# Who issues the first transfers of an attention and mixture-of-experts kernel: one queue, or two

## Chip, cores and metric

The kernel runs on one core of a Trainium2 chip. The metric is the device time of one execution in microseconds (us), lower is better. Five engines take part: TensorE (PE, matmuls), VectorE (DVE), ScalarE (ACT), GpSimd (POOL) and SyncE (SP). Data come from device memory by DMA; a transfer is started by an instruction on one of the engines, and in the kernel before every transfer is started by SP.

## What is computed

Two layers over 256 rows of 1024 values in float32. Layer 0 is stick-breaking attention, layer 1 sliding-window attention with sinks, each followed by a mixture of 32 experts; a last norm ends it. What the change touches is the very first step, the norm and the V projection of layer 0:

```python
def rms_norm(x, g):
    y = xf * lax.rsqrt(jnp.mean(xf * xf, axis=-1, keepdims=True) + RMS_EPS)
    return y * g
...
qkv = rms_norm(h, a_norm[i]) @ a_w_qkv[i]
q, k, v = jnp.split(qkv, 3, axis=-1)
```

The product with the gain `g` is taken on the way in (x times g, then times the weights), and the factor of each row, the inverse root, is multiplied onto the result when it leaves TensorE's accumulators. So the first matmuls need x transposed, the gains and the weights, but not the norm.

## The kernel before

All weights, 416 MB of them for the experts, stream once from memory through `ring`, 12 slots of 2 MB each. SP works through its program in order: it waits until a slot is free (`freed`, counted up by POOL when PE is through with a slot), then issues the transfer of the next slot (`load`, L462). Layer 0's attention uses slots 0 to 7 for its eight weight blocks and slots 8 and 9 as scratch. The experts follow in four groups of 8 for each layer.

The start, by engine:

- SP issues, in this order: `par[:, 0:A_REST]` (identity matrix, 128 columns, and the norm gains, 40 columns, in one transfer of 84 KB, L464); then in three steps, for k = 0 to 1, 2 to 3 and 4 to 7 (`FIRST_BLOCKS`), the part of `xT` (x transposed, L468) and the same part of the first weight block (L470): 256 and 512 KB, 256 and 512 KB, 512 and 1024 KB. I call these parts xt0, w0, xt1, w1, xt2, w2. Then the second weight block (2048 KB), `h` (x by rows, 2 x 512 KB), the constants `tri` (256 KB) and the routers (380 KB), and the six other attention blocks.
- DVE waits for `const_in` (the gains) and `xt_in[i]`, multiplies xT by the gains into `xTa` (L797; 2, 2 and 4 instructions) and signals `gained`.
- PE first runs `WARM_START` = 4 matmuls on zeros (L1148), then waits for `gained` and for the part of the weights (`first_in[i]`, or `landed` for the last) and runs the V projection (L1152): 4, 4 and 8 matmuls for the three parts, and 16 for the second block.
- ACT writes one small zero (L620, which marks `y_act` for the expert stage), then waits for `h` and sums squares (L604). POOL makes the inverse root from that (L523, L526), DVE multiplies it onto the identity (`diag`, L801), and PE turns it into a row (L1175).

The lines on which the order of the start rests:

```python
sp_.dma_start(par[:, 0:A_REST], small_in[:, 0:A_REST]).then_inc(const_in, 16)
for i, (k0, k1) in enumerate(FIRST_BLOCKS):
    sp_.dma_start(flat_xt[:, r], x_t[:, r]).then_inc(xt_in[i], 16)
    sp_.dma_start(slot(A_AT[0])[:, r], w_a[0, :, r]).then_inc(...)
```

Of the kernel before, what the change touches and what calls it, by code (L numbers as in the profile page):

```python
# [28 lines left out]
P = 128  # L29
SEQ, D = 256, 1024  # L30
# [22 lines left out]
FIRST_BLOCKS = ((0, 2), (2, 4), (4, 8))  # L53
# [12 lines left out]
A_ID = 0  # L66
A_GAIN = A_ID + P
A_REST = A_GAIN + N_GAIN * KD
# [27 lines left out]
def bc(ap, axis, n):  # L96

    shape = list(ap.shape)
    assert shape[axis] == 1
    shape[axis] = n  # L100
    return ap.broadcast_to(shape)
# [78 lines left out]
def build(nc, x, x_t, small_in, w_a, w_moe0, w_b, w_moe1, final_norm, out):  # L180
    w_moe = (w_moe0, w_moe1)
    ctx = ExitStack()
    with ctx:
        def sb(name, shape, dt=F32):
            return ctx.enter_context(nc.sbuf_tensor(name, shape, dt))

        def sem(name):
            return ctx.enter_context(nc.semaphore(name))
# [3 lines left out]
        xT = sb("xT", [P, KD, SEQ])  # L192
        oT = sb("oT", [P, KD, SEQ])
        par = sb("par", [P, N_FIXED])
# [14 lines left out]
        ident = par[:, A_ID:A_ID + P]  # L209
# [85 lines left out]
        xt_in = [sem(f"xt_in{i}") for i in range(len(FIRST_BLOCKS))]  # L295
# [5 lines left out]
        freed = sem("freed")  # L301
        x_in = [sem(f"x_in{t}") for t in range(T)]
        const_in = sem("const_in")
        params_in = sem("params_in")
        tri_in = sem("tri_in")
        rope_in = sem("rope_in")
# [82 lines left out]
        def slot(b):  # L389
            return ring[:, b, :]  # L390
# [31 lines left out]
        def passes(eng, layer, before, group, peel=False):  # L422

            def groups(first, r):
                with nc.Fori(first, NG, engines=[eng.engine], hint_back_edge=True) as g:
                    lit = g if r is None else eng.snap(r * NG + g)
                    group(g, eng.snap(lit + before), lit)

            if peel:
                group(0, before, 0)
                groups(1, None)
                eng.wait_ge(routed, layer + 1)
                n = eng.value_load(npass[0:1, layer:layer + 1], min_val=1, max_val=SEQ // CAP)
                with eng.If(n > 1):
                    with eng.Fori(1, n) as r:
                        groups(0, r)
                with eng.Else():
                    eng.nop()  # L440
                return n
            bound = eng.alloc_register(f"bound{layer}")
            eng.reg_mov(bound, 1)
            with nc.Fori(0, bound, engines=[eng.engine]) as r:
                groups(0, r)
                eng.wait_ge(routed, layer + 1)
                n = eng.value_load(npass[0:1, layer:layer + 1], min_val=1, max_val=SEQ // CAP)
                eng.reg_mov(bound, n)
            return n


        @block.sync
        def _(sp_):
            def load(b, src, its=0, used=0, n=SLOT):


                if isinstance(its, int):
                    if its * SLOTS_GROUP + used:
                        sp_.wait_ge(freed, its * SLOTS_GROUP + used)
                else:  # L460
                    sp_.wait_ge(freed, its * SLOTS_GROUP + used)
                sp_.dma_start(slot(b)[:, 0:n], src[:, 0:n]).then_inc(landed[b], 16)  # L462

            sp_.dma_start(par[:, 0:A_REST], small_in[:, 0:A_REST]).then_inc(const_in, 16)  # L464
            flat_xt = xT[:, :, :].rearrange("p k n -> p (k n)")
            for i, (k0, k1) in enumerate(FIRST_BLOCKS):
                r = slice(SEQ * k0, SEQ * k1)
                sp_.dma_start(flat_xt[:, r], x_t[:, r]).then_inc(xt_in[i], 16)  # L468
                r = slice(512 * k0, 512 * k1)
                sp_.dma_start(slot(A_AT[0])[:, r], w_a[0, :, r]).then_inc((*first_in, landed[A_AT[0]])[i], 16)  # L470
            load(A_AT[1], w_a[1])
            for t in range(T):
                sp_.dma_start(h[:, t, :], x[0, P * t:P * (t + 1), :]).then_inc(x_in[t], 16)
            sp_.dma_start(tri, small_in[:, A_TRI:A_TRI + N_TRI]).then_inc(tri_in, 16)
            sp_.dma_start(par[:, A_REST:N_FIXED], small_in[:, A_REST:N_FIXED]).then_inc(params_in, 16)
            for i in range(2, N_A):
                load(A_AT[i], w_a[i])

            def load_group(layer, g, its, lit):

                for s in range(SLOTS_GROUP):
                    used = s + 1
                    if layer == 1:
                        used = FREE_LAP[s] if isinstance(lit, int) and s < RING else s + 1 + N_B + 1
                    src = w_moe[layer][bass.ds(g * SLOTS_GROUP + s, 1)].rearrange("a p n -> (a p) n")
                    load(MOE_AT[layer][s], src, its, used)

            def load_layer(layer, before):
                return passes(sp_, layer, before,
                              lambda g, its, lit: load_group(layer, g, its, lit), peel=True)  # L490

            n1 = load_layer(0, 0)
            its = sp_.snap(n1 * NG)
            for i in range(N_B):
                load(B_AT[i], w_b[i], its, MOE_AT[0].index(B_AT[i]) + 1, KD * 256 if i == 0 else SLOT)
                if i == 2:
                    sp_.wait_ge(freed, its * SLOTS_GROUP + MOE_AT[0].index(SCR_B + 1) + 1)
                    sp_.dma_start(angles_sinks, small_in[:, A_ROPE:N_SMALL]).then_inc(rope_in, 16)
            n2 = load_layer(1, its)
            sp_.wait_ge(freed, sp_.snap((n1 + n2) * NG) * SLOTS_GROUP + N_B + 1 + 1)  # L500
            sp_.dma_start(fgain, bc(final_norm.rearrange("(a n) -> a n", a=1), 0, P)
                          ).then_inc(fgain_in, 16)
            for i in range(2 * T):
                t, r = i // 2, slice(D // 2 * (i % 2), D // 2 * (i % 2 + 1))
                sp_.wait_ge(out_done, i + 1)
                sp_.dma_start(out[0, P * t:P * (t + 1), r], h[:, t, r]).then_inc(stored, 16)
            sp_.wait_ge(stored, 16 * 2 * T)
# [82 lines left out]
        def _(act):  # L590
# [16 lines left out]
            def store_transposed(n, t, gains):  # L607
# [9 lines left out]
                                                    scale=gain[:, gi, k:k + 1])  # L617
                last.then_inc(xt_act, 1)

            nc.scalar.memzero(idx8[:, 0, 0, 0:1]).then_inc(y_act, 1)  # L620


# [136 lines left out]
        def _(dve):  # L759
# [34 lines left out]
            for i, (k0, k1) in enumerate(FIRST_BLOCKS):  # L794
                dve.wait_ge(xt_in[i], 16)
                for k in range(k0, k1):
                    last = V.tensor_scalar(xTa[:, k, :], xT[:, k, :], gain[:, 0, k:k + 1], None, ALU.mult)  # L797
                last.then_inc(gained, 1)
            for t in range(T):
                dve.wait_ge(rstd_done, t + 1)  # L800
                V.tensor_scalar(diag[:, t, :], ident, ss[:, 2, t:t + 1], -1.0, ALU.mult, ALU.mult  # L801
                                ).then_inc(diag_done, 1)
# [249 lines left out]
            def normalise(c):  # L1052
                b = c % 2
                _, w = scored(c)
                dve.wait_ge(p_exp, c + 1)
                link(V.tensor_tensor(sumB[:, b, :], sumB[:, b, :], esB[:, b, :], ALU.add))
                link(V.reciprocal(sumB[:, b, :], sumB[:, b, :]))
                V.tensor_tensor(pB[:, b, :, 0:w], pB[:, b, :, 0:w],
                                bc(sumB[:, b, :].unsqueeze(2), 2, w), ALU.mult).then_inc(p_done, 1)
# [52 lines left out]
            for t in range(T):  # L1112
                dve.wait_ge(rstd_done, T * 4 + t + 1)
                for half in range(2):
                    r = slice(D // 2 * half, D // 2 * (half + 1))
# [429 lines left out]
```

## Time and profile before

| | |
|---|---|
| median of 3 runs | 1126.78 us (1124.87 to 1128.48) |
| the profiled execution | 1126.08 us |
| its span, first to last instruction | 1124.3 us |
| around the span | 1.8 us |
| PE busy | 856.0 us (76% of the span) |
| DMA | 433.86 MB, mean 386 GB/s |
| first useful matmul | 6.56 us after the span's start |

A profile row of the timeline gives the start, the duration, the engine with the line of the kernel, the operation, out<-in and the number of instructions merged; in brackets stands how long the engine was idle before and what ended that. `SPq` rows are the issuing of a transfer, not the transfer. In the rows of DMA issues, KB counts 1024 bytes; GB/s counts 10^9 bytes.

### The profile page before, as it was taken

To read this page: it belongs to the slowest core of one execution; us is meant where nothing else is said; L and a number is where in the kernel's file an instruction comes from. 1 tells how busy PE (TensorE), PEld (TensorE's weight loads), DVE (VectorE), ACT (ScalarE), POOL (GpSimd) and SP (SyncE) were. 2 spreads that over 40 slices of the span, in tenths; PEclk is the share of its full clock that TensorE was granted. 3 is DMA by queue.
4 is the path that set the end of the run, shared out by engine and by line. 5 is a ranking of instruction groups with operands and counts; after the bars stand their busy time and mean duration, and the time that the engine had idled before them with its cause. 6 is when DMAs were issued, how large, how long until landed. Compare 5 with 4: busy or idle time off the path is not lost.

```text
span 1124.3 us, 18451 instructions
## 1 busy us (share of the span) xinstructions
PE 856.0 (76%) x7834; PEld 476.0 (42%) x7834; DVE 180.8 (16%) x500; ACT 232.1 (21%) x537; POOL 18.0 (2%) x38
## 2 busy tenths in 40 slices
PE   9999988976667666865679998888566866586655
PEld 4788454443234322432335645444223422243223
DVE  1223331111000100110013523111000100011001
ACT  1175422121012100220012423113000310021001
POOL 0000000000000000000002000000000000000000
PEclk9999999998789888898889999999888988898889
DMA  9982369999999999999999945999999999999996
GB/s 364 427 356 100 122 236 397 428 428 428 428 428 429 428 427 429 429 428 428 428 427 425 384 195 191 425 426 428 428 428 428 428 429 429 428 429 428 428 428 251
DMA packets 31855, 433.86 MB, mean 386 GB/s; under 512 B 3536, under 2 KB 3792, under 8 KB 5584
## 3 DMA queue, kind: packets, MB, share of 16 engines
q1 hardware_dynamic: 31824, 433.42, 91.5%
q8 instruction: 22, 0.36, 0.1%
q14 instruction: 9, 0.07, 0.0%
HBM read 432.36 MB, written 1.05 MB: 386 GB/s over the span
## 4 chain that ended last, share of the span: by engine, by line
PE 42%; DMA 37%; SPq 13%; ACT 2%; DVE 2%; issue 1%; another core or an unknown queue 1%; DVEq 0%; POOLq 0%; POOL 0%; ACTq 0%
DMA ring<-in_w_moe 37%; SPq L462 13%; PE ps L1336 8%; PE ps L1203 5%; PE ps L1187 5%; PE ps L1324 4%; PE ps L1386 4%; PE ps L1152 2%; PE ps L1410 2%; PE ps L1312 2%; PE ps L1128 2%; PE ps L1436 1%; PE ps L1283 1%; PE ps L1473 1%
## 5 line engine op out<-in xcount | busy, mean ns | idle before, releaser
L1336 PE MATMUL ps<-ring,xT 128*32 128x256 f32 x4096 | 286.0, 430 | 148.0 <-DMA ring<-in_w_moe 138.0
L1336 PEld LDWEIGHTS ps<-ring,xT 128*32 128x32 f32 x4096 | 135.5, 121 | 289.4 <-DMA ring<-in_w_moe 181.7
L1386 PE MATMUL ps<-ring,hT 128*32 128x256 f32 x2048 | 147.8, 437 | 50.8 <-DMA ring<-in_w_moe 38.0
L1386 PEld LDWEIGHTS ps<-ring,hT 128*32 128x32 f32 x2048 | 73.8, 122 | 106.0 <-issue 59.1
L991 DVE COPY oT<-ps 32x256 f32<-32x256 f32 x128 | 53.3, 417 | 267.2 <-PE ps L1386 266.4
L681 ACT ACTIVATE sil<-ps 128x128 f32<-128x128 f32 x64 | 17.8, 278 | 378.1 <-PE ps L1336 378.1
L688 ACT ACTIVATE oT<-ps 32x256 f32<-32x256 f32 x128 | 48.2, 377 | 198.4 <-PE ps L1386 197.7
L986 DVE TENSOR_TENSOR sil<-sil,ps 128x128 f32<-128x128 f32 x64 | 18.4, 288 | 398.7 <-ACT sil L681 398.7
L1312 PE MATMUL ps<-oT 128*128 128x512 f32 x128 | 60.9, 619 | 8.5 <-DVE oT L991 8.5
L1324 PE MATMUL ps<-oT,h 128*128 128x256 f32 x256 | 58.9, 383 | 2.1 <-DVE oT L971 2.1
L1187 PE MATMUL ps<-ring,oT 128*128 128x512 f32 x128 | 56.9, 596 | 0.0
L1203 PE MATMUL ps<-xT,ring 128*128 128x256 f32 x256 | 56.9, 381 | 0.0
L1324 PEld LDWEIGHTS ps<-oT,h 128*128 128x128 f32 x256 | 46.2, 189 | 17.3 <-issue 6.2
L1376 PE MATMUL ps<-par,sil 128*128 128x128 f32 x64 | 21.2, 331 | 40.2 <-DVE sil L986 40.2
L1203 PEld LDWEIGHTS ps<-xT,ring 128*128 128x128 f32 x256 | 48.1, 190 | 7.5 <-issue 1.2
L672 ACT ACTIVATE xT<-ps,par 128x256 f32<-128x256 f32 x64 | 30.4, 474 | 72.5 <-PE ps L1324 72.5
L1312 PEld LDWEIGHTS ps<-oT 128*128 128x128 f32 x128 | 23.9, 197 | 40.5 <-issue 28.4
L1128 PE MATMUL ps<-par 128*128 128x256 f32 x144 | 38.3, 402 | 2.9 <-ACT hT L684 2.9
L1376 PEld LDWEIGHTS ps<-par,sil 128*128 128x128 f32 x64 | 9.1, 142 | 73.7 <-DVE sil L986 71.7
L1187 PEld LDWEIGHTS ps<-ring,oT 128*128 128x128 f32 x128 | 23.6, 190 | 27.4 <-issue 27.4
L684 ACT ACTIVATE hT<-ps 128x128 f32<-128x128 f32 x64 | 17.8, 278 | 71.4 <-PE ps L1376 71.4
L1128 PEld LDWEIGHTS ps<-par 128*128 128x128 f32 x144 | 25.9, 194 | 14.7 <-issue 7.5
(150 smaller groups left out, 507.4 us busy)
## 6 DMA issues: line engine op xcount, KB each, us to landing
ring<-in_w_moe SPq DMA_DIRECT2D x192, 2048.0 KB, 49.3
ring<-in_w_a SPq DMA_DIRECT2D x7, 2048.0 KB, 29.3
ring<-in_w_b SPq DMA_DIRECT2D x4, 2048.0 KB, 41.2
ring<-in_w_a SPq DMA_DIRECT2D x2, 512.0 KB, 5.5
ring<-in_w_a SPq DMA_DIRECT2D x1, 1024.0 KB, 9.2
h<-in_x SPq DMA_DIRECT2D x2, 512.0 KB, 14.5
ring<-in_w_b SPq DMA_DIRECT2D x1, 1024.0 KB, 39.7
out<-h SPq DMA_DIRECT2D x4, 256.0 KB, 2.1
```

The lines of the kernel that those rows point to most:

```text
L462: sp_.dma_start(slot(b)[:, 0:n], src[:, 0:n]).then_inc(landed[b], 16)
L672: nc.scalar.activation(xg[:, k, :], ps[:, B_XG[k % 2], 0:NE * CAP], ACT.Copy, scale=gain[:, gi, k:k + 1]).then_inc(xg_done, 1)
L688: last = nc.scalar.activation(yq[r0:r0 + CAP, 256 * c:256 * (c + 1)], ps[CAP * c:CAP * (c + 1), B_Y, 0:256], ACT.Copy)
L991: last = V.tensor_copy(yq[r0:r0 + CAP, 256 * c:256 * (c + 1)], ps[CAP * c:CAP * (c + 1), B_Y, 0:256])
L1128: MM(ps[:, bank, 2 * P:4 * P], ident, par[:, 0:2 * P], start=True, stop=True)
L1187: last = MM(ps[:, WO_BANKS[layer][i], :], oT[:, m, P * t:P * (t + 1)], w[:, m, :], start=m == 0, stop=m == KD - 1)
L1203: last = MM(ps[:, m % 2, SEQ * j:SEQ * (j + 1)], w[:, k, c0:c0 + P], xT[:, k, :], start=k == 0, stop=k == KD - 1)
L1312: MM(acc[:, t, half, :], selT[:, q, t, :], yq[:, 512 * half:512 * (half + 1)], start=False, stop=False, skip_group_check=True).then_inc(su ...
L1324: last = MM(ps[:, B_XG[k % 2], 0:NE * CAP], h[:, t, P * k:P * (k + 1)], selg[:, t, :], start=t == 0, stop=t == T - 1)
L1336: last = MM(ps[CAP * j:CAP * (j + 1), B_GU, 0:2 * P].rearrange("p (u f) -> p u f", u=2), xg[:, kk, CAP * e:CAP * (e + 1)], w[:, :, k, P * ...
L1376: nc.tensor.transpose(ps[:, B_HT, 0:P], sil[:, b, :], ident).then_inc(ht_psum, 1)
L1386: last = MM(ps[CAP * c:CAP * (c + 1), B_Y, 0:256], hT[:, b, CAP * j:CAP * (j + 1)], w[:, j, 256 * c:256 * (c + 1)], start=j == 0, stop=j = ...
```

## The change

The transfers of `xT` and of the gains move from SP's queue to ACT's; SP's queue begins with the weights. The gains travel without the identity, which becomes a transfer of its own at the end of ACT's five, with a semaphore `ident_in` that DVE waits for ahead of `diag`. ACT issues all five ahead of its small zero. The bytes in sum are the same.

```diff
+        ident_in = sem("ident_in")
...
-            sp_.dma_start(par[:, 0:A_REST], small_in[:, 0:A_REST]).then_inc(const_in, 16)
-            flat_xt = xT[:, :, :].rearrange("p k n -> p (k n)")
             for i, (k0, k1) in enumerate(FIRST_BLOCKS):
-                r = slice(SEQ * k0, SEQ * k1)
-                sp_.dma_start(flat_xt[:, r], x_t[:, r]).then_inc(xt_in[i], 16)
                 r = slice(512 * k0, 512 * k1)
                 sp_.dma_start(slot(A_AT[0])[:, r], w_a[0, :, r]).then_inc((*first_in, landed[A_AT[0]])[i], 16)
...
+            flat_xt = xT[:, :, :].rearrange("p k n -> p (k n)")
+            act.dma_start(par[:, A_GAIN:A_REST], small_in[:, A_GAIN:A_REST]).then_inc(const_in, 16)
+            for i, (k0, k1) in enumerate(FIRST_BLOCKS):
+                r = slice(SEQ * k0, SEQ * k1)
+                act.dma_start(flat_xt[:, r], x_t[:, r]).then_inc(xt_in[i], 16)
+            act.dma_start(ident, small_in[:, A_ID:A_ID + P]).then_inc(ident_in, 16)
             nc.scalar.memzero(idx8[:, 0, 0, 0:1]).then_inc(y_act, 1)
...
+            dve.wait_ge(ident_in, 16)
             for t in range(T):
                 dve.wait_ge(rstd_done, t + 1)
```

SP's program at its start, before:

```order
L464 DMA par<-in_small 128x168
L468 DMA xT<-in_xt 128x512
L470 DMA ring<-in_w_a 128x1024
L468 DMA xT<-in_xt 128x512
L470 DMA ring<-in_w_a 128x1024
L468 DMA xT<-in_xt 128x1024
L470 DMA ring<-in_w_a 128x2048
L462 DMA ring<-in_w_a 128x4096
L473 DMA h<-in_x 128x1024 x2
```

and after:

```order
L467 DMA ring<-in_w_a 128x1024 x2
L467 DMA ring<-in_w_a 128x2048
L463 DMA ring<-in_w_a 128x4096
L470 DMA h<-in_x 128x1024 x2
L471 DMA ring<-in_small 128x512
L472 DMA par<-in_small 128x760
```

Four issues have gone from the head of SP's queue, and w0 is now its first. ACT's program at its start, before:

```order
L620 ACT_TABLE_LOAD
L620 ACTIVATE idx8<-idx8 128x1
L604 ACTIVATE ring,ss<-h 128x1024 [waits x_in0]
L604 ACTIVATE ring,ss<-h 128x1024 [waits x_in1]
L632 ACTIVATE ring<-ps 128x256 [waits qk_psum,zeroed]
```

and after:

```order
L618 DMA par<-in_small 128x40
L621 DMA xT<-in_xt 128x512 x2
L621 DMA xT<-in_xt 128x1024
L622 DMA par<-in_small 128x128
L623 ACT_TABLE_LOAD
L623 ACTIVATE idx8<-idx8 128x1
L601 ACTIVATE ring,ss<-h 128x1024 [waits x_in0]
```

The five issues stand ahead of the loading of the activation table and of everything else on ACT.

## Rows read from the trace of the kernel before

**Rows 1.** Windows by stage: busy time of each engine, granted clock, DMA share, GB/s.
```profile
core 0: us, PE busy (x) PEld busy (x) DVE busy (x) ACT busy (x) POOL busy (x), PEclk, DMA share, GB/s
0.00:30.00 30.00, 27.22 (x66) 13.30 (x67) 6.45 (x19) 3.79 (x6) 2.23 (x10) 1.00 0.93 369
30.00:150.00 120.00, 119.29 (x567) 86.18 (x567) 30.73 (x66) 53.94 (x67) 2.91 (x6) 1.00 0.64 263
150.00:190.00 40.00, 32.95 (x367) 20.59 (x369) 10.90 (x54) 12.39 (x27) 0.93 (x3) 1.00 0.70 269
190.00:590.00 400.00, 280.81 (x3076) 144.22 (x3065) 42.97 (x117) 60.18 (x152) 0.00 (x0) 0.88 1.01 428
```

**Rows 2.** Waits of SP's queue in 30 to 190 us: total, times, longest.
```profile
SPq L462 <- POOLq L532: 160.0, 16, 24.7
```

**Rows 3.** Chain of work that ended last, start and duration: 0 to 8, then 20 to 60 us.
```profile
0.71 0.39 SPq L464
1.10 0.05 issue
1.15 0.43 SPq L468
1.58 0.05 issue
1.63 4.79 DMA ring<-in_w_a
6.42 0.14 issue
...
27.84 6.87 PE ps L1152 x16
34.71 13.81 PE ps L1203 x64
```

**Rows 4.** Timeline of PE, 0 to 22 us.
```profile
1.48 3.78 PE L1148 MATMUL ps<-ring 128*128 128x256 f32 x8 [1.48 <-POOL ring L515]
6.56 20.84 PE L1152 MATMUL ps<-ring,oT 128*128 128x512 f32 x48 [1.30 <-DMA ring<-in_w_a]
```

**Rows 5.** Timeline of DVE, 0 to 24 us.
```profile
5.16 0.61 DVE L797 TENSOR_SCALAR oT<-xT,par 128x256 f32<-128x256 f32 x2 [4.30 <-DMA xT<-in_xt]
...
21.17 0.29 DVE L801 TENSOR_SCALAR ring<-par,ss 128x128 f32<-128x128 f32 x1 [9.73 <-POOL ss L526]
```

**Rows 6.** DMA issues: size of each and median us from issue to landing.
```profile
ring<-in_w_a SPq DMA_DIRECT2D x2, 512.0 KB, 5.5
ring<-in_w_a SPq DMA_DIRECT2D x1, 1024.0 KB, 9.2
xT<-in_xt SPq DMA_DIRECT2D x2, 256.0 KB, 4.7
par<-in_small SPq DMA_DIRECT2D x1, 84.0 KB, 2.0
```

**Rows 7.** The tile xT: its DMAs' time to landing.
```profile
DMA to landing us min/median/max: 3.9/5.4/7.2
```

**Rows 8.** Windows of the start; the columns are those of rows 1.
```profile
0.00:2.00 2.00, 0.52 (x1) 0.50 (x2) 0.06 (x1) 1.28 (x1) 0.74 (x6) 1.00 0.10 19
2.00:3.00 1.00, 1.00 (x4) 0.74 (x3) 0.00 (x0) 0.20 (x1) 0.00 (x0) 1.00 0.58 166
3.00:4.00 1.00, 1.00 (x4) 0.81 (x3) 0.00 (x0) 0.00 (x0) 0.00 (x0) 1.00 0.66 178
4.00:5.00 1.00, 1.00 (x3) 0.45 (x2) 0.00 (x0) 0.00 (x0) 0.00 (x0) 1.00 0.95 336
5.00:6.00 1.00, 0.26 (x1) 0.00 (x0) 0.61 (x2) 0.00 (x0) 0.00 (x0) 1.00 1.02 328
6.00:7.00 1.00, 0.44 (x1) 0.30 (x2) 0.00 (x0) 0.00 (x0) 0.00 (x0) 1.00 0.94 229
```

**Rows 9.** Timeline of SP's queue, 0 to 8 us: the later issues.
```profile
2.57 0.43 SPq L470 DMA_DIRECT2D ring<-in_w_a  x1
3.05 0.43 SPq L468 DMA_DIRECT2D xT<-in_xt  x1
3.52 0.63 SPq L470 DMA_DIRECT2D ring<-in_w_a  x1
```

**Rows 10.** Timeline of ACT, 0 to 22 us.
```profile
0.72 1.28 ACT L620 ACT_TABLE_LOAD   x1 [0.72 <-PEq L1525]
2.01 0.20 ACT L620 ACTIVATE idx<-idx 128x1 uint32<-128x1 uint32 x1
18.98 1.06 ACT L604 ACTIVATE ring<-h 128x1024 f32<-128x1024 f32 x1 [16.76 <-DMA h<-in_x]
```

## Prediction, made before the changed kernel was run

> **What bounds the kernel now.** I read the stage table first, to learn whether a shift of the start survives to the end, and then the first 8 us closely. From 190 to 590 us the DMA engines are full (share 1.01, 428 GB/s) and PE is not (280.81 us busy of 400): the experts' weights set the pace. From 30 to 150 us it is the reverse: PE is busy for 119.29 of 120 us and DMA at 0.64 [rows 1]. The two stages are tied together by `freed`: in 30 to 190 us SP waits 16 times, 160.0 us in total, for POOL to report that PE is through with a slot [rows 2]. So a microsecond that PE starts earlier or later moves the slots that come free, the loads that follow, the full stream behind them and the end. I count a shift of the first useful matmul one to one on the total; no stage between has slack that would swallow it or add to it.
>
> That first matmul stands at 6.56 us, after PE has sat idle for 1.30 us, and from there PE runs 48 records in 20.84 us, one each 0.434 us, without a gap, then L1175, 16 more and the 64 of L1203 at 34.71 [rows 3, 4]. What released it is in the chain: SP issues par at 0.71, xt0 at 1.15, w0 at 1.63, and w0 lands 4.79 us later, at 6.42 [rows 3]. The other input is earlier: xt0 lands 3.9 us after 1.15, at 5.05 [rows 3, 7], DVE starts at 5.16 and is done 0.61 us later, at 5.77 [rows 5]. So w0 is last by 0.65 us, and the whole effect of the change lies in the time at which the later of two things stands: w0, and xt0 multiplied by the gains.
>
> **What the change removes, adds and moves.** *Issue time.* w0 is issued at 0.71 instead of 1.63: 0.92 us earlier. xt0 is second on ACT, whose first instruction stood at 0.72 [rows 10]; by SP's rows (0.39 us for the small one, 0.05 us between) it is issued at about 1.16, where it was. If w0's landing followed its issue, w0 would stand at 5.50 and the time at which PE starts would be set by xt0's product at 5.77, plus 0.14: 5.91, a gain of 0.65 us.
>
> *Bytes.* But landing does not follow issue alone. Adding up the windows [rows 8], 38 kB had moved by 2 us, 204 by 3, 382 by 4, 718 by 5, 1046 by 6, 1275 by 7. par, xt0 and w0 together are 84 + 256 + 512 = 852 KB [rows 6], 872 thousand bytes, which is reached at 5.47: w0 lands 0.95 us after its last byte is due. xt0's 340 KB (348 thousand) are reached at 3.81, and it lands 1.24 us after. So at the start transfers are limited by bytes, and the question is which bytes stand ahead of w0 and xt0 now. The two of them and the gains are 20 + 256 + 512 = 788 KB, 807 thousand bytes; the identity's 64 KB are gone from the front. No row of this trace shows two queues side by side, so I bound it:
>
> (a) w0 last, with only what is needed ahead: 807 are reached at 5.27 on the curve of rows 8, plus 0.95 + 0.14 gives the first matmul at 6.36, 0.2 us earlier.
> (b) both queues moving equally: when w0's 512 KB are through, ACT's queue has moved as many (the gains, xt0 and most of xt1), 1024 KB or 1049 thousand, reached at 6.01: matmul at 7.10, 0.5 us later. xt0 would be in at 552 KB (565 thousand), 4.54 + 1.24 + 0.11 + 0.61 + 0.14 = 6.64, and not last.
> (c) xt0 last of the 807: 5.27 + 1.24 + 0.86 = 7.37, 0.8 us later. That is the upper end.
>
> *The curve itself.* Between 2 and 4 us the DMA engines were busy for only 0.58 and 0.66 and moved 166 and 178 GB/s, against 336 and 328 in the next two [rows 8], although xt0 and w0 had been issued by 2.05. With the weights issued 0.92 us earlier and a second queue beside them these two microseconds may fill. At 332 GB/s from 2.0 on, (a) becomes 2.0 + 769/332 = 4.32, plus 1.09 = 5.41, which is 1.15 us earlier, the lower end; (b) becomes 2.0 + 1011/332 = 5.05, plus 1.09 = 6.14, 0.4 us earlier; (c) 6.42, 0.1 us earlier.
>
> Of these I take a place near (b), because both queues hold work from about 0.7 us on, with the curve half improved: between 7.10 and 6.14 is 6.62, and the pair of (a) has its middle at 5.89. Weighted towards (b), **6.45 us**, a shift of -0.1 us.
>
> The Trainium skill's page "DMA: Bandwidth & Descriptors" (section "Issuing engines are not separate DMA queues") speaks against the change: transfers issued by several engines run on the same 16 DMA engines and interleave, and only the time on the issuing sequencer is saved. By that rule the curve of bytes keeps its shape and what is left is the issue time, at most 0.92 us here, less whatever interleaving puts ahead of w0, as in (b).
>
> *The parts behind the first.* PE needs w1 after 8 records, 3.47 us after the first, at 10.03 before; it landed at 2.57 + 6.2 = 8.8 (5.5 us is the mean of 4.79 and that 6.2), so 1.2 us of cover [rows 3, 6, 9]. In case (b) it would have both queues' 2068 KB ahead or with it, all due by about 9.2, so it lands near 10.1 against a need of 10.6: covered. w2 lands at 3.52 + 9.2 = 12.7 and is needed at 6.56 + 6.94 = 13.5; the bytes up to it are 84 KB fewer less 20, the same but for the identity. Cover 0.8 us, and it is only used up if PE starts at 5.7 or earlier while w2 does not move; this caps the gain near 0.8 us if the later curve stays. xt1 and xt2 go earlier or stay. Cost 0.
>
> *ACT.* Five issues of about 0.44 us by SP's rows are 2.2 us, after which the table load and the zero (1.28 + 0.20) end near 4.4 instead of 2.21. ACT's next work is at 18.98 [rows 10], so 14.6 us of cover; y_act is asked for only in the expert stage, beyond 150 us. Cost 0. If issuing on ACT were slow (bounded by the 1.28 us of the table load, should that come to stand ahead after all), xt0 would be issued at 2.4 and land at about 6.3, product at 7.1: 0.7 us later, within the same end as (c).
>
> *The identity.* It is the last of ACT's five, issued near 2.7; with 1.1 MB ahead of it it lands by about 9. DVE waits for it ahead of `diag`, which started at 21.17 when POOL's result came [rows 5]. Queued behind that wait is nothing before 21.17. Cost 0, cover 12 us.
>
> *SP.* Four issues less, 1.9 us, bring the second block and h earlier into the queue; their order among themselves and the bytes ahead of them stay, so h lands at 18.98 or up to a microsecond earlier, and nobody on the path waits for it (PE reaches L1175 at 27.4 without a gap).
>
> **The sum.** Profiled execution 1126.08 - 0.1 = 1126.0; it lies 0.7 us below the median of the three runs, so against the median 1126.78 - 0.1 = **1126.7 us**. What a measurement of this kernel can tell from no change is about 0.3%, 3.4 us; the three runs themselves lie 3.6 us apart. Every end worked out above is smaller than that.
>
> **Rivals.** *Issue time comes back in full* (chance 0.25). The idle DMA share in 2 to 4 us speaks for it: w0 and xt0 both land about 0.9 us earlier, PE starts near 5.6, the total is 1125.9. Against it: xt0's issue stands where it was, and w2's cover of 0.8 us.
>
> *Sharing makes w0 or xt0 late* (0.17), the case on the slower side. The mechanism: xt1's and xt2's packets, which used to stand behind w0, now run beside it. It decides as soon as more than 64 KB of them get through before w0 is complete, since that is all that the identity has freed. Price 0.5 to 0.8 us, total 1127.4. For it: the window of 6 to 7 us moves only 229 GB/s, so a few late bytes cost much there. Against it: the improved curve.
>
> *The clock falls in the longer gap* (0.03). The warm matmuls took 0.47 us per record of 256 columns, the useful ones 0.434 for 512 [rows 4]: the first ran at half the rate of the second, 1.2 against 2.4 GHz, though the granted clock reads 1.00. The 1.30 us of idle time between them did not lose the high level. If PE waits until 7.4, the gap is 2.1 us; if the level were lost, another 3.78 us at half rate would cost 1.9 us, with the 0.8 in all 2.7: 1129.5.
>
> *Something outside the start moves* (0.05), such as the expert stage finding another rhythm with its DMA; nothing in the diff reaches it but the shift itself. SP's waits in 190 to 590 us are on slots, and a shift of all of them is neutral. I price it at more than 3.4 us either way, 0.03 for faster, 0.02 for slower.
>
> **How the numbers follow.** Forecast, a shift within 0.4 us either way: 0.50. The rivals 0.25, 0.17, 0.03 and 0.05. All of the first four lie within 0.3% of 1126.78, so within 0.3% has 0.95, faster 0.03, slower 0.02; I move 0.01 from the middle to faster for the spread of the runs. The range holds the shifts of -1.15 to +0.8 with the uncertainty of a median of runs that lie 3.6 us apart: 1125.0 to 1128.2.
>
> **What would show it.** In the changed kernel's trace the first L1156 matmul (L1152 before) stands between 5.4 and 7.4 us; the releaser of its idle time tells (a) or (b) (DMA of the weights) from (c) (DVE). DMA share in 2 to 4 us above 0.8 shows the improved curve. No gap should stand in the 48 records that follow, DVE's `diag` should still be released by POOL and not by a DMA, and every later stage should be displaced by the shift and nothing else. The prediction is wrong if a stage beyond 190 us changes its length by more than a microsecond or two, or if PE stops for w1 or w2.

## Result and profile after

The changed kernel takes 1130.53 us (median of 6 runs, 1130.01 to 1131.58), the kernel before 1127.44 us (6 runs beside them, 1124.87 to 1128.48). The ratio of the means is 1.0032, 95% interval 1.0020 to 1.0044: 3.6 us slower by the means, 3.1 by the medians, at the edge of what the prediction called measurable, and outside its range of 1125.0 to 1128.2. The profiled execution took 1131.58 us, the highest of its six, with a span of 1129.7, against 1124.3. Here and below, three executions far above all others of the same kernel are left out of every comparison (1166.97 and 1166.63 us of the kernel before, 2841.25 us of the one with `WARM_START = 7`).

The chain of work that ended last begins like this in the changed kernel (start and duration in us, columns as in [rows 3]; L1156 is the V projection, L1207 the Q/K projection, L1152 and L1203 before):

```profile
0.72 0.41 ACTq L618
1.13 0.03 issue
1.16 7.20 DMA xT<-in_xt
8.36 0.03 issue
...
8.46 0.63 DVE oT L800 x2
9.09 0.04 issue
9.13 23.91 PE ps L1156 x48
33.04 0.44 PE ps L1179 x4
33.48 6.87 PE ps L1156 x16
40.35 13.81 PE ps L1207 x64
```

Two things are to be seen against [rows 3, 4]. First, the weights are no longer last: x's first part is, and it lands 7.20 us after its issue in place of 3.9, so the first useful matmul stands at 9.13 in place of 6.56, 2.57 us later. Second, the same 48 records take 23.91 us in place of 20.84, 3.07 us more. Together the Q/K projection begins 5.64 us later, at 40.35 instead of 34.71. From there on nothing changes: PE is 5.66 us behind the kernel before at 206 us, 5.6 behind at 626 us and 5.5 behind at the end, and the span is 5.4 us longer.

The windows of the start show why the records are slow (columns as in [rows 1]):

```profile
5.00:6.00 1.00, 0.22 (x1) 0.00 (x0) 0.00 (x0) 0.20 (x1) 0.00 (x0) 1.00 0.87 248
8.00:10.00 2.00, 0.87 (x1) 0.50 (x2) 0.62 (x2) 0.00 (x0) 0.00 (x0) 0.61 1.12 466
10.00:12.00 2.00, 2.00 (x4) 0.82 (x3) 0.00 (x0) 0.00 (x0) 0.00 (x0) 0.50 1.04 440
12.00:14.00 2.00, 2.00 (x4) 0.87 (x3) 0.61 (x2) 0.00 (x0) 0.00 (x0) 0.50 0.93 397
14.00:16.00 2.00, 2.00 (x4) 0.74 (x3) 0.00 (x0) 0.00 (x0) 0.00 (x0) 0.68 0.97 408
```

PE was idle for 3.91 us, the granted clock fell to 0.50 (1.2 of 2.4 GHz), and until about 15 us each record took 0.86 us in place of 0.434, some seven of them.

Why x is late stands in the packets that each queue moved. q1 is SP's queue, q10 is ACT's; packets, MB and share of the DMA engines, in 2 to 4, then 4 to 6, 8 to 10 and 10 to 12 us:

```profile
q1 hardware_dynamic: 137, 0.52, 70.9%
q10 hardware_dynamic: 118, 0.02, 7.1%
...
q1 hardware_dynamic: 107, 0.41, 58.2%
q10 hardware_dynamic: 108, 0.17, 32.9%
...
q1 hardware_dynamic: 93, 0.75, 88.9%
q10 hardware_dynamic: 90, 0.18, 22.9%
...
q1 hardware_dynamic: 51, 0.77, 89.9%
q10 hardware_dynamic: 49, 0.11, 14.0%
```

The two queues move nearly the same number of packets, not the same number of bytes. Over the whole run ACT's queue counts 720 packets for five transfers of 128 rows, 640 rows in all, so a packet is a row of one partition (or a completion, 16 for each transfer: 80). A row of x's first part has 2 KB, a row of the gains 160 bytes; beside them go weight rows of 4 KB (w0, w1), 8 KB (w2) and 16 KB (the blocks behind). In 2 to 4 us it was the rows of 160 bytes that took their turns with rows of 4 KB. From 4 to 12 us ACT's queue got 29%, 19% and 13% of the bytes in the three windows shown, and the longer it lagged, the bigger the rows it had to take turns with: the third part of x landed 15.3 us after its issue (7.2 before, [rows 7]).

The Trainium skill says this in its page "DMA: Bandwidth & Descriptors", section "Queues, rings and completion order": each DMA engine goes round its queues packet by packet. The counts agree. The same page of the Trainium skill calls some 9 to 17 descriptors typical of a packet; here the counts decide for turns of about one row: even in the single microseconds from 12 to 15 us, about one row of each queue for each of the 16 DMA engines, they are 19 and 20, 19 and 22, 24 and 22. The trace does not name the DMA engine of a packet, so single turns are not shown.

### The profile page after: what moved, and what is told of

It is laid out like the page before. It is cut to its first block, busy times and chain, and to the rows that moved or that the text cites. A ratio compares the mean times of both kernels' runs of the same rounds, so it can differ in the third digit from the quotient of the medians.

```text
span 1129.7 us, 18453 instructions
## 1 busy us (share of the span) xinstructions
PE 854.3 (76%) x7834; PEld 474.9 (42%) x7834; DVE 181.1 (16%) x500; ACT 232.1 (21%) x537; POOL 18.0 (2%) x38
## 4 chain that ended last, share of the span: by engine, by line
PE 34%; DMA 31%; SPq 29%; ACT 2%; DVE 2%; issue 2%; DVEq 0%; POOLq 0%; ACTq 0%; POOL 0%
DMA ring<-in_w_moe 31%; SPq L463 29%; PE ps L1340 6%; PE ps L1207 5%; PE ps L1191 5%; PE ps L1390 3%; PE ps L1156 3%; PE ps L1414 2%; PE ps L1328 2%; PE ps L1316 2%; PE ps L1440 1%; PE ps L1287 1%; DMA xT<-in_xt 1%; PE ps L1477 1%; PE ps L1248 1%
## 5 line engine op out<-in xcount | busy, mean ns | idle before, releaser
L1191 PE MATMUL ps<-ring,oT 128*128 128x512 f32 x128 | 56.9, 596 | 0.0
L1207 PE MATMUL ps<-xT,ring 128*128 128x256 f32 x256 | 56.9, 381 | 0.0
L1207 PEld LDWEIGHTS ps<-xT,ring 128*128 128x128 f32 x256 | 48.1, 190 | 7.5 <-issue 1.2
L1132 PE MATMUL ps<-par 128*128 128x256 f32 x144 | 37.5, 396 | 2.9 <-ACT hT L687 2.9
L1156 PE MATMUL ps<-ring,oT 128*128 128x512 f32 x64 | 30.9, 646 | 3.9 <-DVE oT L800 3.9
## 6 DMA issues: line engine op xcount, KB each, us to landing
h<-in_x SPq DMA_DIRECT2D x2, 512.0 KB, 16.1
```

The costliest lines, as they stand in the source:

```text
L1132: MM(ps[:, bank, 2 * P:4 * P], ident, par[:, 0:2 * P], start=True, stop=True)
L1156: return MM(ps[:, 4 + 2 * half + t, :], xTa[:, k, P * t:P * (t + 1)], wv[:, k, :], start=k == 0, stop=k == KD - 1)
L1191: last = MM(ps[:, WO_BANKS[layer][i], :], oT[:, m, P * t:P * (t + 1)], w[:, m, :], start=m == 0, stop=m == KD - 1)
L1207: last = MM(ps[:, m % 2, SEQ * j:SEQ * (j + 1)], w[:, k, c0:c0 + P], xT[:, k, :], start=k == 0, stop=k == KD - 1)
```

## Experiments

The time to compare is the begin of the Q/K projection in the chain: 34.71 us before, 40.35 changed. It is read to 0.1 us, where medians of the whole scatter by a microsecond, but from one execution of each kernel; what other executions do is seen further below, where the kernel before is profiled three times. Ratios are against the kernel before on the same chip.

**The queues change places.** SP issues gains, x and identity; ACT issues the first weights and what stood beside them.

```diff
-sp_.dma_start(slot(A_AT[0])[:, r], w_a[0, :, r])...     # and w_a[1], h, tri, routers
+act.dma_start(slot(A_AT[0])[:, r], w_a[0, :, r])...
-act.dma_start(flat_xt[:, r], x_t[:, r])...              # and gains, identity
+sp_.dma_start(flat_xt[:, r], x_t[:, r])...
```

> Edit against the changed kernel: the two queues change places. SP issues gains, the three parts of x transposed and the identity, then the attention weights from the third block on; ACT issues w0, w1, w2, the second weight block, x by rows, the triangular constants and the routers. Theory (turns): each DMA engine takes a row (packet) from one queue and then one from the other, whoever issued them, so x transposed with its rows of 2 KB is late beside weights with rows of 4, 8 and 16 KB: it does not matter which engine issues which. Expected: x's first part lands near 8.4 us, the first useful matmul stands near 9.1, the granted clock falls to 0.5 after it, the Q/K projection begins near 40.3, total within 1 us of the changed kernel's. Rival (ACT's queue has the lower share by itself): x's first part lands by 5 us, w0 is the late one, beyond 7 us, and the weights take over 15 us where x did; the first useful matmul is released by the DMA of the weights.

Timeline of DVE and PE, first rows; then the packets in 8 to 10 us:

```profile
8.05 0.61 DVE L800 TENSOR_SCALAR oT<-xT,par 128x256 f32<-128x256 f32 x2 [7.19 <-DMA xT<-in_xt]
...
1.48 3.44 PE L1152 MATMUL ps<-ring 128*128 128x256 f32 x8 [1.48 <-POOL ring L510]
8.71 23.82 PE L1156 MATMUL ps<-ring,oT 128*128 128x512 f32 x48 [3.79 <-DVE oT L800]
34.87 0.97 PE L1179 MATMUL ps<-ring 128*128 128x128 f32 x4 [2.33 <-DMA ring<-in_small]
...
q10 hardware_dynamic: 81, 0.66, 77.3%
q1 hardware_dynamic: 81, 0.19, 24.5%
```

x issued by SP is nearly as late (7.9 us; expected 8.4), the weights issued by ACT are in time, and the clock is low in the same way (the granted clock reads 0.50 in 8 to 14 us). So it is not ACT's queue. The counts in the windows beside this one are 124 and 118, 61 and 63; in 4 to 6 us they are 91 and 74. The Q/K projection came at 44.1, not at 40.3, and the total at 1135.34 (ratio 1.0069, 1.0049 to 1.0089): my edit had put the constants `tri` on the queue that now took turns with SP's 16 KB rows, they landed 30.1 us after their issue, PE waited 2.33 us for them and ran the next 16 records in 8.29 instead of 6.87 us. In 12 to 18 us the two queues again moved nearly equal numbers of packets (41 and 42, 53 and 54, 127 and 118), so it is the same mechanism once more, which I had not foreseen in my own edit.

**x in one transfer.** Same bytes, a third of the rows.

```diff
-for i, (k0, k1) in enumerate(FIRST_BLOCKS):
-    act.dma_start(flat_xt[:, r], x_t[:, r]).then_inc(xt_in[i], 16)
+act.dma_start(flat_xt, x_t[:, :]).then_inc(xt_in[0], 16)
```

> Edit against the changed kernel: x transposed is one transfer of 128 rows of 8 KB, 1024 KB, in place of three with rows of 2, 2 and 4 KB; all its products wait for it. Theory (turns): what counts is the number of rows, so the whole x costs as many turns as its first part did; it lands when some 2068 KB have moved, near 9.7 us (the third part landed at 17.4 before), the first useful matmul stands near 10.4, the clock falls as before, the Q/K projection begins near 41.6. Rival (ACT's queue gets a fixed fifth of the bytes): 1044 KB at a fifth of the rate land near 17.4, first useful matmul near 18.2, Q/K projection near 49.

```profile
1.17 8.91 DMA xT<-in_xt
...
10.85 22.85 PE ps L1154 x48
```

All 1024 KB were there at 10.08 us (expected 9.7), where in the changed kernel only 256 KB were at 8.36 and the whole at 17.4. Four times the bytes for 1.7 us more: rows set most of the price, bytes little of it. Total 1132.61 us, ratio 1.0049 (1.0034 to 1.0065), Q/K projection at 41.0, since everything waits for the whole x.

**SP held back** until x's first part has landed.

```diff
 for i, (k0, k1) in enumerate(FIRST_BLOCKS):
+    if i == 1:
+        sp_.wait_ge(xt_in[0], 16)
     sp_.dma_start(slot(A_AT[0])[:, r], w_a[0, :, r])...
```

> Edit against the changed kernel: SP waits until x's first part has landed before it issues w1 and all that follows. Theory (turns): x's first part then has only w0 beside it, 788 KB in all, due by 4.7 us on the changed kernel's curve of bytes; it lands near 5.9, the first useful matmul stands at 6.7, the idle time ahead of it is 1.5 us and the clock stays at 1.00; w1 lands by 9.5, before its need at 10.2; the Q/K projection begins at 34.9 and the total is within 1 us of the kernel before. Rival (the first transfers on ACT are slow by themselves, by table loading, set-up or a lower share of that queue): x's first part still lands after 7.5 us and SP's wait only adds to it; Q/K projection at 40 or later.

```profile
1.17 5.04 DMA xT<-in_xt
...
6.98 23.03 PE ps L1158 x48
```

x's first part landed at 6.21 (expected 5.9; 8.36 in the changed kernel), so SP's run-ahead made it late. But 48 records took 23.03 us: Q/K projection at 37.3, not 34.9. Total 1127.82, ratio 1.0012 (1.0001 to 1.0023). I took the 2.2 us for the clock alone and tested that:

**SP held back, PE kept busy** (`WARM_START = 8` in place of 4).

> Edit against the kernel in which SP waits for x's first part: 8 matmuls on zeros instead of 4, which keep PE busy until 7.0 us. Theory: there the late start cost 0.4 us and the clock 2.2 us of the Q/K projection's 37.3; with PE busy the 2.2 us go and it begins at 35.2, and the total comes down by about 2 us in the profiled execution, 1 to 2 in the median. Rival (the 5 slow records there came from weights that were not in yet, since SP's wait delayed them): it stays at 37.3.

```profile
6.99 3.70 PE L1158 MATMUL ps<-ring,oT 128*128 128x512 f32 x8
12.30 17.40 PE L1158 MATMUL ps<-ring,oT 128*128 128x512 f32 x40 [1.61 <-DMA ring<-in_w_a]
```

The first eight records ran fast, as wanted, and then PE stood 1.61 us for w1, which SP's wait had delayed to 12.17 (I had expected 9.5). The Q/K projection came at 37.0 instead of 35.2. The slow records had mostly hidden the late weights; the rival, which said that the begin would stay at 37.3, was right. Total 1127.29, ratio 1.0002 (0.9992 to 1.0011).

**Changed kernel, PE kept busy** (`WARM_START = 13`).

> Edit against the changed kernel: 13 matmuls on zeros at the start in place of 4, which is warm-up work until about 9 us. Theory: the 3.9 us of idle time let the clock fall, which cost 7 records 0.43 us each, 3.07 us; with PE kept busy the granted clock stays at 1.00, the 16 records of the first two parts take 6.94 us and end at 16.1, but the product of x's third part stands only at 18.6, so a wait of 2.6 us takes the place of the slow records: Q/K projection at 39.8, only 0.5 us earlier, total the same as the changed kernel's. Rival 1: the new wait of 2.6 us lets the clock fall again, Q/K projection near 42.9. Rival 2: the slow records were not due to the idle time, the granted clock is 0.5 here too from 9 us on and the Q/K projection stays at 40.3.

```profile
9.14 7.34 PE L1156 MATMUL ps<-ring,oT 128*128 128x512 f32 x16
18.61 14.00 PE L1156 MATMUL ps<-ring,oT 128*128 128x512 f32 x32 [2.12 <-DVE oT L800]
...
10.00:12.00 2.00, 2.00 (x6) 0.94 (x5) 0.00 (x0) 0.00 (x0) 0.00 (x0) 1.00 1.04 440
```

As expected: granted clock 1.00, but a wait of 2.12 us for the third part of x stands where the slow records were, Q/K projection at 39.9 (expected 39.8), total 1131.61 us, ratio 1.0044 (1.0031 to 1.0056), no better than the changed kernel. So of the 5.64 us only 0.4 come back when the clock stays high: the late third part of x takes the place of nearly all that the slow records cost. The second wait of 2.12 us did not lose the clock.

**Gains and identity back on SP's queue**, x stays on ACT's.

```diff
+sp_.dma_start(par[:, 0:A_REST], small_in[:, 0:A_REST]).then_inc(const_in, 16)   # first on SP
-act.dma_start(par[:, A_GAIN:A_REST], ...).then_inc(const_in, 16)
-act.dma_start(ident, ...).then_inc(ident_in, 16)
```

> Edit against the changed kernel: only the gains and the identity go back, as one transfer of 84 KB, to the head of SP's queue; x transposed stays on ACT's queue in three parts. Theory (turns): the 128 small rows of the gains no longer stand ahead of x's first part, which now takes its turns against par's small rows and lands by 4.5 us (8.4 in the changed kernel); w0 takes its turns against x's second part, is there after 84 + 512 + 512 = 1108 KB, due by 5.8, and lands near 6.8. First useful matmul near 6.9, 2.2 us earlier than in the changed kernel and released by the weights, no stall behind it (x's third part by 10), Q/K projection at 35.1 if the clock holds through 1.7 us of idle time, 37.5 if it does not; total within 0.1% of the kernel before, or 0.25% above. Rival (a second queue is late whatever its rows are): x's first part lands after 7 us and the first useful matmul is released by DVE.

```profile
5.21 0.61 DVE L798 TENSOR_SCALAR oT<-xT,par 128x256 f32<-128x256 f32 x2 [4.36 <-DMA xT<-in_xt]
...
7.78 23.55 PE L1153 MATMUL ps<-ring,oT 128*128 128x512 f32 x48 [2.52 <-DMA ring<-in_w_a]
```

x's first part lands at 5.1 instead of 8.36, 3.2 us earlier. Two things changed for it at once: the 128 rows of 160 bytes no longer stand ahead of it, and the rows that it takes turns with are the small ones of `par` first. No run tells the two apart. Now w0 is last, at 7.65 (expected 6.8), since it takes turns with x's second part (105 and 116 packets in 6 to 8 us); the idle time is 2.52 us and the clock is low behind it. Q/K projection at 38.65 (expected 37.5 with a low clock), total 1129.11, ratio 1.0013 (1.0003 to 1.0023). Undoing this one part takes back 1.7 of the 5.64 us.

**Only x's first part on ACT's queue**, all else as in the kernel before, identity late.

```diff
+act.dma_start(flat_xt[:, 0:2 * SEQ], x_t[:, 0:2 * SEQ]).then_inc(xt_in[0], 16)
 # SP: gains, w0, x part 2, w1, x part 3, w2, w_a[1], h, tri, routers, identity, ...
```

> Edit against the changed kernel: only x's first part (256 KB) is issued by ACT; the gains stand at the head of SP's queue, then w0, x's second part, w1, x's third part, w2 and the rest as before, the identity after the routers. Theory (turns): x's first part has the gains (20 KB) beside it for its first turns and lands by 4.8 us, w0 by 5.7 (788 KB in all); the first useful matmul stands near 5.8, 0.8 us earlier than in the kernel before, the idle time is 0.6 us and the clock stays, no stall for the second and third part: Q/K projection at 33.9, total 0.8 us below the kernel before, more if that loses its clock at times. Rival (a second queue beside the first always delays): first useful matmul at 6.6 or later.

x's first part landed at 4.7 as expected, w0 at 6.51 where I expected 5.7. First useful matmul 6.64, which is the rival's number, Q/K projection 34.79 (expected 33.9), total 1126.58, ratio 1.0008 (0.9999 to 1.0017): neutral. Even the best use of the second queue that I found gains nothing. The curve of bytes puts w0's last byte at about 5.1, so it landed 1.4 us behind it and not 0.95: this lag is not a constant.

**The identity alone**, all on SP's queue.

```diff
-sp_.dma_start(par[:, 0:A_REST], small_in[:, 0:A_REST]).then_inc(const_in, 16)
+sp_.dma_start(par[:, A_GAIN:A_REST], small_in[:, A_GAIN:A_REST]).then_inc(const_in, 16)
 load(A_AT[1], w_a[1])
+sp_.dma_start(ident, small_in[:, A_ID:A_ID + P]).then_inc(ident_in, 16)
```

> Edit against the kernel before: the part of the change that concerns the identity, alone. All transfers stay on SP's queue; the gains (20 KB) stand at its head, the identity is a transfer of its own behind the second weight block. Theory: 64 KB fewer ahead of w0, which lands 0.1 to 0.2 us earlier; first useful matmul at 6.4 to 6.5, Q/K projection at 34.6, total the same as before. So this part of the change is neutral and the whole loss lies in the queue. Rival (the gains' rows of 160 bytes cost as much as rows of 672, or more): first useful matmul at 6.6 or later.

First useful matmul at 6.78, Q/K projection at 34.93: nothing gained at the start (expected 0.2 us; the rival, by which 128 small rows cost as much as 128 larger ones, said 6.6 or later), yet the ratio was 0.9986 (0.9977 to 0.9996). It was run again:

> The kernel before with the identity in a transfer of its own, once more, because its ratio of 0.9986 was lower than a start at 34.93 us instead of 34.71 explains. Theory: its idle time ahead of the first useful matmul is as long as in the kernel before, it keeps the clock by chance in some executions, its runs split in two groups about 2 to 3 us apart, and its ratio here lies between 0.999 and 1.0005. Rival: 64 KB fewer at the head really gain 0.1%, ratio 0.9986 again.

Now 1.0005 (0.9997 to 1.0014), with the Q/K projection at 34.89. The first ratio did not come back, so this part of the change is neutral.

**The kernel before, fewer matmuls on zeros** (`WARM_START = 2`).

> Edit against the kernel before: 2 matmuls on zeros instead of 4, so the idle time ahead of the first useful matmul is 3.2 us; transfers are untouched. Theory: the clock is lost as in the changed kernel, or is not yet at its high level; the first useful matmul stays at 6.56, about 7 records take 0.86 us each, and the Q/K projection begins near 37.8, total 3 us above the kernel before. This measures the clock's part by itself, and says that of the changed kernel's 5.64 us some 2.5 are the late start and 3.1 the clock. Rival (the slow records of the changed kernel come from the transfers that run beside them, not from the clock): Q/K projection stays at 34.7 and the total does not move.

```profile
6.62 23.81 PE L1152 MATMUL ps<-ring,oT 128*128 128x512 f32 x48 [3.07 <-DMA ring<-in_w_a]
```

Transfers untouched, first useful matmul untouched, 48 records in 23.81 instead of 20.84, Q/K projection at 37.7 (expected 37.8). A low clock costs 3.0 us by itself at the start. It was not lost here: the four records on zeros began 0.43 us apart or more, the low rate for 256 columns, so it had not yet been high. But the median moved by only 1.5 us (1128.11, ratio 1.0013, 1.0004 to 1.0022), half of it; as for the changed kernel, 3.1 to 3.6 of 5.64. So something in the kernel before's own median had to be looked for.

**The kernel before, profiled again, twice.**

> The kernel before, unchanged, profiled and timed once more, because its runs lie between 1124.8 and 1129.5 us, wider than those of the changed kernel. Theory (edge): its 1.30 us of idle time ahead of the first useful matmul is near the point from which the clock is lost (1.71 us lost 5 records' worth, 2.2 us, in the run where SP was held back), so that some executions lose it: a profile shows either a Q/K projection that begins at 34.7 with a total near 1125.5, or one near 37 with a total near 1128. Rival: every execution begins the Q/K projection at 34.7, and the spread of the totals comes from the expert stages.

> The kernel before once more, one look. In its second profile the idle time was 1.72 us, longer than where SP was held back (1.71), and the clock was kept. If the clock's loss is a matter of chance at that length, a third profile may show it: Q/K projection near 37 and a total of 1127 to 1129. If not, 34.7 to 35.1 and a total near 1126, and the spread of the timed runs of the kernel before stays unexplained by the start.

The records on zeros and the first useful ones in the second, then in the third profile; last, a window of the third (columns as in [rows 1]):

```profile
1.48 3.43 PE L1148 MATMUL ps<-ring 128*128 128x256 f32 x8 [1.48 <-POOL ring L515]
6.64 20.84 PE L1152 MATMUL ps<-ring,oT 128*128 128x512 f32 x48 [1.72 <-DMA ring<-in_w_a]
...
1.48 3.78 PE L1148 MATMUL ps<-ring 128*128 128x256 f32 x8 [1.48 <-POOL ring L515]
6.72 22.90 PE L1152 MATMUL ps<-ring,oT 128*128 128x512 f32 x48 [1.46 <-DMA ring<-in_w_a]
...
7.00:8.00 1.00, 1.00 (x2) 0.48 (x2) 0.00 (x0) 0.00 (x0) 0.00 (x0) 1.00 0.97 324
```

The third one began with a low clock: Q/K projection at 36.94, span 1127.0 against 1124.3 and 1124.6. It had been idle for 1.46 us, less than the second with 1.72. So the same kernel loses 2.1 us in some executions, and the length of the idle time alone does not tell which. The records on zeros tell more. A record of 256 columns begins 0.43 us behind the one before it at the low level and 0.22 us at the high one. In the second profile the high level came before the eight were through, hence 3.43 us in place of 3.78. In the first ([rows 4]) and in the third all eight ran at the low level; in the first the clock was high when the weights came, in the third it was not, and five more records ran slowly. Nothing had been lost there: the high level came late. The second profile's runs had a median of 1127.05, ratio 1.0010 (1.0000 to 1.0019), for an identical kernel, which is a measure of what such ratios are worth.

**The kernel before, PE busy until the weights come** (`WARM_START = 7`), twice, and the same with the identity moved.

> Edit against the kernel before: 7 matmuls on zeros instead of 4, which ends them at about 6.5 us, so that no idle time stands ahead of the first useful matmul. Theory (edge): the Q/K projection begins at 34.7 to 34.9 in the profile as before, but no execution loses the clock, so the runs are narrower, 1124.8 to 1126.5, and the median is about 1 us lower, 1125.5. Rival: the spread stays as it is, and the median is equal or up to 0.5 us higher since the last warm matmul holds up the first useful one.

> The kernel before with 7 matmuls on zeros instead of 4, once more beside the same runs of the kernel before. Theory: no execution loses the clock, all runs lie within 2 us, highest run 1 us or more below the highest of the kernel before, median equal to 1 us below. Rival: spread and median as in the kernel before.

> The kernel before with the identity in a transfer of its own behind the second weight block, and 7 matmuls on zeros instead of 4. Theory: the kernel before loses the high clock in part of its executions (its third profile: 22.90 us for the 48 records in place of 20.84, Q/K projection at 36.94); with no more than 0.5 us of idle time ahead of the first useful matmul none does. Expected: Q/K projection at 34.7 to 35.1, all runs within 2 us of each other, median 1 to 2 us below the kernel before on the same chip. Rival: the spread of the kernel before comes from elsewhere, and median and spread here are the same as its own.

The records on zeros in the three:

```profile
1.48 4.94 PE L1148 MATMUL ps<-ring 128*128 128x256 f32 x14 [1.48 <-POOL ring L515]
1.48 6.08 PE L1148 MATMUL ps<-ring 128*128 128x256 f32 x14 [1.48 <-POOL ring L515]
1.49 5.65 PE L1151 MATMUL ps<-ring 128*128 128x256 f32 x14 [1.49 <-POOL ring L517]
```

The same 14 records take three different times, since the high level came at 4.9, 7.2 and 6.3 us, although PE had begun at 1.48 or 1.49 in each. The Q/K projection began at 35.1, 35.5 and 35.1. The runs lie between 1125.2 and 1126.9, 1125.9 and 1127.2, 1125.8 and 1127.6, where those of the kernel before beside them reach from 1124.65 to 1128.69 and from 1124.99 to 1128.09. The top has gone down by 1.8, 0.9 and 0.5 us, as it would if a clock that comes late in part of the executions were some of what spreads the kernel before. It is not all: the runs still lie 1.3 to 1.7 us apart. The bottom has gone up: the last warm matmuls run beyond the landing of the weights (7.40 us in one profile) and hold up the first useful one. I had expected medians about 1 us lower; they are equal, as the rivals said: 1126.44, 1126.56 and 1126.25, ratios 0.9999 (0.9990 to 1.0009), 1.0003 (0.9994 to 1.0012) and 1.0001 (0.9992 to 1.0009). No kernel tried beats the kernel before in a way that came back.

## Why the prediction was wrong

**The bound of the bytes was the step that failed.** Cases (a) to (c) asked how many bytes stand ahead of w0 and of x's first part and took "both queues moving equally" as equal bytes; (c), "xt0 last of the 807", was called the upper end. The traces show nearly equal numbers of rows. x's first part comes after 16 turns (8 rows for each DMA engine of the gains, 8 of its own), and in these turns SP's queue moves about 16 rows for each engine, which is all of w0 and all of w1: 20 + 256 + 1024 = 1300 KB, not 788. With what is in flight on top, the windows of the changed kernel sum to about 1.5 million bytes at 7.1 us, 1.24 us ahead of its landing. First useful matmul 9.13, against an end of 7.37. What misled me is that no row before showed two queues, and I bounded the unknown by quantities (bytes, issue times) of a single one. The gains' 20 KB I costed as 20 KB; they took half of the 16 turns. With them back on SP's queue x's first part landed 3.2 us earlier, of which a part belongs to the smaller rows beside it.

**The rival "sharing makes w0 or xt0 late" (0.17)** had the direction, but named the wrong rows: it feared that x's later parts would delay w0. w0 landed 1.6 us earlier; the weights delayed x. The price of 0.5 to 0.8 us was 2.57 for the first useful matmul.

**The clock rival had the right mechanism, a price too low and far too small a chance.** I priced a gap of 2.1 us and 1.9 us of loss, chance 0.03. The gap was 3.91 us and the loss 3.07. And it was a wrong reading that the 1.30 us of idle time "did not lose the high level": the prediction itself had found the records ahead of them at the low one, so there was none to lose. That it had come when the weights landed was luck in part: of three profiles of the kernel before one had it only after five more records.

**"xt1 and xt2 go earlier or stay"** was wrong for the same reason: the third part of x lands at 17.4 instead of 10.3. In the changed kernel that is hidden behind the slow records by 0.5 us; without them it costs nearly what they cost.

**Right:** the shift goes through to the end. Over the profiled executions the begin of the Q/K projection moves by +5.6 (changed), +2.6 (SP held), +6.3 (x in one), +5.2 (13 warm), +3.0 (2 warm), +9.4 (queues exchanged), +3.9 (gains and identity back) us, and the span by +5.4, +2.5, +6.5, +5.1, +2.9, +9.5, +3.8. Two executions fit less well: SP held with PE busy has +2.3 and +3.2, and the identity alone +0.2 and +1.8, of which most arose in the expert stages (PE was 0.25 us behind the kernel before at 208 us, 0.6 at 626, 1.8 at 771). So some of the spread has nothing to do with the start; its cause stays open. Comparing lowest with lowest run gives 1130.01 - 1124.87 = 5.1 us; the medians differ by 3.1. That the kernel before pays part of the loss itself, in the executions in which its clock comes late, is a part of this that the third profile shows; how often it does was not counted. w0 does land earlier when it is first (4.1 us after 0.71, at 4.8 instead of 6.42), only nobody waits for it any more. The DMA engines did fill in 3 to 4 us (share 0.96 and 361 GB/s, [rows 8] had 0.66 and 178), not in 2 to 3 (0.60). ACT's five issues took 2.9 us, not 2.2, and are hidden.

**The identity's cover** was 1.9 us, not 12: issued at 2.86, it took 16.1 us to land, near 18.9, and DVE needed it at 20.8. It cost nothing, but it was near.

**The rule of the Trainium skill** that I quoted (page "DMA: Bandwidth & Descriptors", section "Issuing engines are not separate DMA queues"), that several issuing engines interleave on the same DMA engines and save only issue time, agrees with the trace as far as it goes. I drew from it a harmless interleaving. How it interleaves, by rows and not by bytes, was what made x late.

What stays open: why the high level comes at another time in each execution of the same start, what spreads the executions by a further microsecond or so, and why a landing lags the last byte by 0.95 us in one kernel and 1.4 in another.

## What to carry to other kernels

Two queues that were both full shared the DMA engines by rows here, from 160 bytes to 16 KB, and not by bytes: do not set a transfer with small rows that someone waits for beside a queue that runs ahead with large ones, and count 128 tiny rows as the same number of turns as 128 large ones. To move a wanted transfer onto a second queue gained nothing in any run here; in the kernel before, with one queue in the order of need, the first twelve transfers landed in the order of their issue. Where a warm-up on zeros is only just long enough, look at several executions: the clock can be high at its end in some and low in others.

## What was unexpected about the hardware

- Packets of the two queues were nearly equal in number while both had work: 137 to 118, 107 to 108, 89 to 86, 93 to 90, 51 to 49, 38 to 42 and 57 to 61 in the changed kernel from 2 to 16 us, while their bytes differed up to 7 to 1 (0.77 and 0.11 MB in 10 to 12 us) and, with the rows of 160 bytes, by more (0.52 and 0.02 MB in 2 to 4 us).
- PE began its matmuls on zeros at 1.48 or 1.49 us in every profile. Where the high level came during them, it came between 4.4 and 7.2 us. Where the last records before the idle time ran at the high level, TensorE went on at it after 0.53, 1.61, 1.66, 1.72, 1.81 and 2.12 us of idle time, and was at the low one after 3.79, 3.91 and 5.83 (with 3.91, in the changed kernel, only the last of the eight had been a little shorter). Where all of them had run at the low level, it was high after 1.30 and 1.51 us and low after 1.46, 1.71, 2.52 and 3.07.
- In those last four the granted clock reads 1.00 although records took 0.86 us each; after 3.79, 3.91 and 5.83 us it reads 0.50. The time of a record, not that column, tells the level at the start of a kernel.
